# Context phases as generators, woven into the first retention projection

## The chip, the cores and the metric

One Trainium2 chip, all 8 cores. Each core runs the same program on its own two of the 16 batches (NB = 2); no data passes between cores. The time is the device time of the slowest core in microseconds.

## The reference

One layer with two branches. Cut to what matters here:

```python
h_c = modulate(rms_norm(ctx, g_pre), shift_c, scale_c)          # ctx: 256 tokens per batch
fc_in, fc_gate, qc, kc, vc, rc_gate = split(h_c @ w_in)
_, st_fwd, st_bwd = bidirectional_retention(qc, kc, vc, ..., zero_state)   # only the states are used

h = modulate(rms_norm(x, g_pre), shift, scale)                   # x: 2048 tokens per batch
f_in, f_gate, q, k, v, r_gate = split(h @ w_in)
ret, _, _ = bidirectional_retention(rotary(q), rotary(k), v, ..., st_fwd, st_bwd)
y = concat([fourier_branch(f_in, f_gate), gated_retention(ret, r_gate)]) @ w_out
out = x + gate * rms_norm(y, g_post)
```

The context is needed only for the two start states (per head 128 x 128) of each batch. `gate` comes from another product, of SiLU(c) with a third of `w_ada`.

## The kernel before, in words

The program is written as Python that records operations; each engine (PE, ACT, DVE, POOL, SP) executes its own operations in the order in which they were recorded, and the recorder adds the semaphore waits from the byte ranges and PSUM banks that operations touch. So the order of the code is the order of every queue, DMA issues included: SP issues the loads of x and ctx, the gate vectors, the stores of the gate product and the copy of x to the output; POOL issues the weights and the output stores.

For each of the two batches: phase A (norm, transpose, modulate x into `hT`), the Fourier phase, the retention phase, the output phase. In batch 0, between the Fourier and the retention phase, stand the two context phases (lines 991 to 993) and the gate part (995).

- `ctx_phase(b)` (608 to 642) loads two tiles of 128 tokens of ctx, and `norm_transpose` (538 to 606, here with ring=1, so in three steps one after the other) makes `hTc`: squares on ACT (line 564), an rsqrt chain of 14 small DVE operations (566), scaled copies on ACT and DVE (575, 577), 16 transposes on PE, modulated copies (587, 589). Then for each tile 64 matmuls of 128 columns for k and v (619 to 627), two decay products on DVE, one copy on ACT, and last 2 x 8 matmuls for the two states (634 to 642). 320 PE instructions in all for both batches.
- `gate_part()` (510 to 529) loads 8 pieces of `w_ada` on POOL's queue (`WADG`) and two vectors on SP's queue, makes two replicated copies on DVE (518), 4 x 8 matmuls of 512 columns, and stores the product of each batch (`ggw`, to `gg_scr`). Both stores read one buffer, so the second batch's products on DVE wait for the first store.
- `xcopy(b)` (933) is one DMA on SP's queue that copies x of the batch, 8.4 MB, from HBM to the output in HBM; the output phase adds to it. It waits for nothing.
- `retention_phase(b)` (749 to 924) has `proj(h)` (775), a generator of 20 steps: 16 tiles of 8 matmuls of 384 columns with a copy on ACT each, PSUM banks 0 to 3, and 4 gate blocks of 8 matmuls of 512 columns with a SiLU on ACT each. `adv(g, n)` (901) advances a generator by n steps. Head 0's projection is run alone (905), the others are woven into the work of the head before. Behind it `tail_rot` does the rotary products on DVE while PE does 12 tiles of the next projection.

Helpers record most operations, so that the profile's lines are theirs: L392 `mm` (matmuls), L403 `tr` (transposes), L409 `act`, L413 `tt`, L428 and L430 `cp`, L184 and L187 DMAs, L518 the replicated copies. In the rows R is the one SBUF tensor and ps the PSUM banks.

Of the kernel before, what the change touches and what calls it, by code (L numbers as in the profile page):

```python
# [258 lines left out]
def build_program(stages=("ctx", "A", "F", "R", "O"), nb=NB, dumps=(), lvl=99):  # L259
# [6 lines left out]
    ctx_d = din("ctx", [NB, LC, D])  # L266
# [23 lines left out]
    ps = [st.enter_context(nc.psum_tensor("ps%d" % i, [128, 512], F32)) for i in range(8)]  # L290
# [92 lines left out]
    S0b = [v32(o_S0 + b * 4096, 1024).rearrange("p (s h e) -> p s h e", s=2, h=4) for b in range(NB)]  # L383
# [42 lines left out]
    def cp(eng, out, in_):  # L426
        if eng == "act":
            S.op("act", lambda e: e.activation(out=out, in_=in_, func=ACTF.Copy), [in_], [out])  # L428
        else:
            S.op(eng, lambda e: e.tensor_copy(out=out, in_=in_), [in_], [out])  # L430
# [107 lines left out]
    def norm_transpose(src_tiles, row, dst, ntile, PA, GS=4, banks=None, tag="xt", ring=2, hook=None):  # L538
        o_xt = [PA.take(4096) for _ in range(ring * GS)]
        o_xn = [PA.take(2048) for _ in range(2)]  # L540
        o_junk = PA.take(2048) if ring == 2 else 0
        o_ssq2 = [PA.take(16) for _ in range(2)]
        o_var = PA.take(16)
        o_tA = PA.take(16)
        o_tB = PA.take(16)
        o_rs2 = [PA.take(16) for _ in range(2)]
        groups = list(range(0, ntile, GS))

        def ctxg(g0):
            gi_ = g0 // GS  # L550
            nt = min(GS, ntile - g0)
            bo = 4 * (gi_ % 2) if banks is None else banks
            return gi_, nt, bo, o_ssq2[gi_ % 2], o_rs2[gi_ % 2], GS * (gi_ % ring)

        def st1(g0):
            gi_, nt, bo, o_ssq, o_rs, so = ctxg(g0)
            ssq = v32(o_ssq, GS)
            S.op("dve", lambda e, ssq=ssq: e.memset(ssq, 0.0), [], [ssq])
            for t in range(nt):
                xt = v32(o_xt[so + t], 1024)  # L560
                o_ = S.dma("sp", "%s%d" % (tag, so + t), [(xt, src_tiles[g0 + t])], writes=[xt])
                if o_ is not None:
                    LASTX[0] = o_["tok"]
                act(v16(o_xn[t % 2], 1024) if ring == 1 else v16(o_junk, 1024), xt, ACTF.Square, accum_out=ssq[:, t:t + 1])
            ts("dve", v32(o_var, GS), ssq, 1.0 / D, EPS, ALU.mult, ALU.add)
            rsqrt_chain(o_var, v32(o_rs, GS), o_tA, o_tB, GS)

        def st2(g0):
            gi_, nt, bo, o_ssq, o_rs, so = ctxg(g0)
            rs = v32(o_rs, GS)  # L570
            for t in range(nt):
                xt = v32(o_xt[so + t], 1024)
                xn = v16(o_xn[t % 2], 1024)
                if t % 2 == 0:
                    act(xn, xt, ACTF.Copy, scale=rs[:, t:t + 1])
                else:
                    ts("dve", xn, xt, rs[:, t:t + 1], None, ALU.mult)
                tr([(psb[bo + ic // 2][:, (ic % 2) * 512 + t * 128:(ic % 2) * 512 + (t + 1) * 128],
                     xn[:, ic * 128:(ic + 1) * 128]) for ic in range(8)])

        def st3(g0):
            gi_, nt, bo, o_ssq, o_rs, so = ctxg(g0)
            for ic in range(8):
                src = psb[bo + ic // 2][:, (ic % 2) * 512:(ic % 2) * 512 + nt * 128]
                dstv = dst[:, ic, g0 * 128:(g0 + nt) * 128]
                if (ic // 2) % 2 == 0:
                    act(dstv, src, ACTF.Identity, scale=aT[:, ic, row:row + 1], bias=shT[:, ic, row:row + 1])
                else:
                    ts("dve", dstv, src, aT[:, ic, row:row + 1], shT[:, ic, row:row + 1], ALU.mult, ALU.add)

        if ring == 2 and len(groups) > 1:
            st1(groups[0])
            for k, g0 in enumerate(groups):
                st2(g0)
                if k + 1 < len(groups):
                    st1(groups[k + 1])
                if k == 0 and hook is not None:
                    hook()
                st3(g0)
                yield g0  # L600
        else:
            for g0 in groups:
                st1(g0)
                st2(g0)
                st3(g0)
                yield g0

    def ctx_phase(b):
        PA = Arena(P0 + 37248)
        o_hTc = PA.take(8 * 256 * 2)  # L610
        hTc = v16(o_hTc, 2048).rearrange("p (k n) -> p k n", k=8)
        o_kf = [PA.take(1024) for _ in range(2)]
        o_kb = [PA.take(1024) for _ in range(2)]
        o_v = [PA.take(1024) for _ in range(2)]
        for _ in norm_transpose([ctx_d[b, t * 128:(t + 1) * 128, :] for t in range(2)], 2, hTc, 2, PA, GS=2, ring=1):
            pass
        for t in range(2):
            kb_, vb_ = ps[4 + 2 * t], ps[5 + 2 * t]
            items = []
            for h in range(4):  # L620
                for ic in range(8):
                    items.append((kb_[:, h * 128:(h + 1) * 128], hTc[:, ic, t * 128:(t + 1) * 128],
                                  W(ic, 1024 + h * 384 + 128, 1024 + h * 384 + 256), ic == 0, ic == 7))
                for ic in range(8):
                    items.append((vb_[:, h * 128:(h + 1) * 128], hTc[:, ic, t * 128:(t + 1) * 128],
                                  W(ic, 1024 + h * 384 + 256, 1024 + h * 384 + 384), ic == 0, ic == 7))
            mm(items)
            kf, kbv, vv = v16(o_kf[t], 512), v16(o_kb[t], 512), v16(o_v[t], 512)
            tf = KT[:, 2, :, :] if t == 0 else KT[:, 0, :, :]
            tb = KT[:, 1, :, :] if t == 0 else KT[:, 3, :, :]  # L630
            tt("dve", kf.rearrange("p (h d) -> p h d", h=4), kb_[:, :].rearrange("p (h d) -> p h d", h=4), tf, ALU.mult)
            tt("dve", kbv.rearrange("p (h d) -> p h d", h=4), kb_[:, :].rearrange("p (h d) -> p h d", h=4), tb, ALU.mult)
            cp("act", vv, vb_[:, :])
        for s in range(2):
            items = []
            for h in range(4):
                for t in range(2):
                    kk = v16(o_kf[t] if s == 0 else o_kb[t], 512)
                    items.append((ps[s][:, h * 128:(h + 1) * 128], kk[:, h * 128:(h + 1) * 128],
                                  v16(o_v[t], 512)[:, h * 128:(h + 1) * 128], t == 0, t == 1))  # L640
            mm(items)
            cp("act", S0b[b][:, s, :, :], ps[s][:, :].rearrange("p (h e) -> p h e", h=4))

    A_BASE = P0 + 41408

# [100 lines left out]
            else:  # L746
                G_(1)

    def retention_phase(b):
        PA = Arena(P0)  # L750
        o_qkv0 = PA.take(16 * 384 * 2)
        qkvs = [v16(o_qkv0, 16 * 384).rearrange("p (t c) -> p t c", t=16),
# [22 lines left out]
        def proj(h):  # L775
            qkv, sgT = qkvs[h % 2], sgTs[h % 2]
            for t in range(16):
                pq = ps[t % 4] if t < 12 else ps[t % 2]
                mm([(pq[:, 0:384], hT[:, ic, t * 128:(t + 1) * 128], W(ic, 1024 + h * 384, 1024 + (h + 1) * 384),
                     ic == 0, ic == 7) for ic in range(8)])  # L780
                cp("act", qkv[:, t, :], pq[:, 0:384])
                yield
            for tg in range(4):
                pg = ps[tg % 2]
                mm([(pg[:, :], W(ic, 2560 + h * 128, 2560 + (h + 1) * 128), hT[:, ic, tg * 512:(tg + 1) * 512],
                     ic == 0, ic == 7) for ic in range(8)])
                act(sgT[:, tg * 512:(tg + 1) * 512], pg[:, :], ACTF.Silu)
                yield
# [113 lines left out]
            for _ in range(n):  # L902
                next(g, None)

        for _ in proj(0):
            pass
        for h in range(4):
            nxt = proj(h + 1) if h + 1 < 4 else iter(())
# [68 lines left out]
    def drain(gen):  # L977
        for _ in gen:
            pass
# [7 lines left out]
    for b in range(nb):  # L987
        if "F" in stages:
            fourier_phase(b)
        if b == 0:  # L990
            if "ctx" in stages:
                for bb in range(nb):
                    ctx_phase(bb)
            if lvl >= 3:
                gate_part()
        if "O" in stages:
            xcopy(b)
        if "R" in stages:
            retention_phase(b)
        if "O" in stages:  # L1000
            drain(out_phase(b))
        if b + 1 < nb and "A" in stages:
            drain(phase_A(b + 1, base=P0 + 37504, ring=1))
            load_R1()
# [49 lines left out]
```

How the kernel before makes its waits and increments, by code:

```python
        def run(engine_name, eng):  # L173
            for o in self.eng_ops[engine_name]:
                for (kind, key, val) in o["waits"]:
                    v = self.eng_ops[key][val]["count"] if kind == "e" else val
                    eng.wait_ge(sems[(kind, key)], v)
                if o["kind"] == "op":
                    ins = o["fn"](eng)
                    if o["signal"]:
                        ins.then_inc(sems[("e", engine_name)], 1)
                else:
                    for (out_ap, in_ap) in o["pairs"]:
                        eng.dma_start(out=out_ap, in_=in_ap, **o["kw"]).then_inc(sems[("d", o["semkey"])], 16)
            if engine_name == "sp":
                for k, v in final_dma.items():
                    eng.wait_ge(sems[("d", k)], v)
```

## Time and profile before

| | |
|---|---|
| median of 3 runs | 1229.93 us (1228.99 to 1230.06) |
| profiled execution | 1236.27 us |
| its span, slowest core (5) | 1234.4 us |
| spans of the 8 cores | 1220.2 to 1234.4 us |
| granted TensorE clock, mean of a core | 0.815 to 0.849 |
| busy PE / DVE / ACT / POOL | 769.0 / 536.0 / 548.1 / 148.3 us |
| DMA | 79.36 MB, mean 64 GB/s |

The span runs from the first to the last instruction of a core. The profile and the trace come from one execution, on its slowest core; a group of instructions is named by line, engine, operation and shapes. Granted clock is the share of 2.4 GHz that TensorE got.

### The profile page before, as it was taken

How to read it: one execution, taken by the hardware profiler on the slowest of the kernel's cores; microseconds unless marked ns; L12 is line 12 of the kernel's file. 1: busy time of each engine (PE TensorE's matmuls, PEld its weight loads, DVE VectorE, ACT ScalarE, POOL GpSimd, SP SyncE). 2: the span in 40 equal slices, each digit the busy share in tenths (PEclk: the TensorE clock that was granted, in tenths of full speed). 3: DMA queues.
4: the chain of work that ended last, by engine and by line, in shares of the span. 5: the costliest groups of instructions: out<-in, count | busy, mean ns of one | idle time of the engine just before them, and what ended most of it. 6: DMA issues, size and time to landing. Idle time of an engine off the chain costs nothing.

```text
span 1234.4 us, 18281 instructions; the slowest of 8 cores (1220.2 to 1234.4 us)
## 1 busy us (share of the span) xinstructions
PE 769.0 (62%) x5144; PEld 474.7 (38%) x5144; DVE 536.0 (43%) x1353; ACT 548.1 (44%) x1182; POOL 148.3 (12%) x381
## 2 busy tenths in 40 slices
PE   0135879845998696448822113778699968735970
PEld 0123546535555454234302112545455544413420
DVE  2134444433325656672343301444434556576242
ACT  1265636423245545254634512636435453634532
POOL 3012000100002303031120000000002030322121
PEclk9997878756899898768965566989989989857995
DMA  8999000050790000515856794000000000040467
GB/s 131 234 224 117 13 1 18 13 125 1 136 166 6 1 2 1 86 53 86 133 92 160 161 151 88 1 1 1 1 1 2 1 2 1 19 69 1 63 95 116
DMA packets 33714, 79.36 MB, mean 64 GB/s; under 512 B 15696, under 2 KB 17232, under 8 KB 33104
## 3 DMA queue, kind: packets, MB, share of 16 engines
q0 software_dynamic: 26128, 39.16, 22.0%
q1 hardware_dynamic: 7488, 39.04, 13.5%
q8 instruction: 44, 0.72, 0.3%
q14 instruction: 54, 0.44, 0.1%
HBM read 82.75 MB, written 34.60 MB: 95 GB/s over the span
## 4 chain that ended last, share of the span: by engine, by line
PE 39%; DVE 21%; ACT 16%; issue 11%; DMA 8%; POOL 1%; DVEq 1%; SPq 1%; ACTq 0%; POOLq 0%
PE ps L392 35%; ACT R L428 10%; DVE R L685 6%; DVE R L413 5%; ACT R L409 5%; PE ps L403 4%; DVE R L424 4%; DMA R<-c_R 4%; DMA R<-x 3%; DVE R L420 2%; DVE R L717 1%; DVE R L859 1%; DVEq L177 1%; DMA R<-gnT 1%; ACT ps L409 1%
## 5 line engine op out<-in xcount | busy, mean ns | idle before, releaser
L392 PE MATMUL ps<-R 128*128 128x128 bf16 (+4 forms) x4344 | 703.3, 319 | 230.8 <-ACT R L428 101.6
L392 PEld LDWEIGHTS ps<-R 128*128 128x128 bf16 x4344 | 407.0, 109 | 510.5 <-issue 326.7
L428 ACT ACTIVATE R<-ps 128x384 bf16<-128x384 f32 (+5 forms) x764 | 357.0, 518 | 382.3 <-PE ps L392 242.6
L403 PE MATMUL ps<-R 128*128 128x128 bf16 x800 | 103.7, 279 | 198.4 <-ACT R L409 154.1
L413 DVE TENSOR_TENSOR R<-R 128x4 f32<-128x4 f32 (+6 forms) x424 | 134.4, 331 | 163.8 <-ACT ps L409 91.8
L403 PEld LDWEIGHTS ps<-R 128*128 128x128 bf16 x800 | 75.1, 128 | 212.4 <-issue 211.8
L409 ACT ACTIVATE R<-R 128x128 bf16<-128x128 bf16 (+4 forms) x132 | 88.1, 708 | 147.5 <-DVE R L424 63.7
L430 POOL CAST R<-R 128x128 bf16<-128x128 f32 x240 | 64.8, 293 | 546.7 <-DVE R L424 417.7
L685 DVE CAST R<-ps 128x512 bf16<-128x512 f32 x32 | 74.6, 2330 | 128.7 <-ACT R L428 73.2
L424 DVE SCALAR_TENSOR_TENSOR R<-R,ps 128x128 f32<-128x128 f32 x240 | 70.6, 344 | 68.2 <-PE ps L392 40.6
L413 DVE TENSOR_TENSOR R<-ps,R 128x512 bf16<-128x512 f32 (+1 forms) x76 | 50.5, 685 | 51.4 <-PE ps L392 48.5
L859 DVE BATCH_NORM_STATS2 R<-ps 128x6 f32<-128x128 f32 x128 | 38.1, 298 | 60.9 <-PE ps L392 51.3
L409 ACT ACTIVATE R<-ps 128x512 bf16<-128x512 f32 x64 | 47.9, 749 | 36.1 <-PE ps L392 36.1
L409 ACT ACTIVATE ps<-ps 128x512 f32<-128x512 f32 x64 | 37.3, 582 | 58.8 <-DVE R L953 53.5
L420 DVE TENSOR_SCALAR R<-R 128x4 f32<-128x4 f32 (+3 forms) x112 | 19.8, 180 | 75.6 <-ACT R L409 65.6
L424 DVE SCALAR_TENSOR_TENSOR R<-R 128x1024 f32<-128x1024 f32 (+3 forms) x53 | 43.4, 856 | 3.2 <-DVE R L413 0.2
L184 POOL DMA_DIRECT2D out<-R x32 | 27.2, 851 | 141.8 <-DVE R L424 133.8
L717 DVE CAST R<-ps 128x256 bf16<-128x256 f32 x64 | 27.1, 423 | 38.0 <-ACT R L428 24.7
L418 DVE TENSOR_SCALAR R<-R 128x1024 bf16<-128x1024 f32 (+4 forms) x43 | 19.0, 458 | 43.3 <-ACT R L409 23.5
L420 POOL TENSOR_SCALAR R<-R 128x128 bf16<-128x128 bf16 x64 | 27.6, 443 | 65.6 <-DVE R L424 65.6
L409 ACT ACTIVATE R<-ps,R 128x512 bf16<-128x512 bf16 (+1 forms) x40 | 26.2, 736 | 19.1 <-PE ps L403 14.2
L184 POOL DMA_DIRECT2D R<-w_ada x16 | 8.6, 605 | 141.5 <-PE ps L392 141.5
(28 smaller groups left out, 115.7 us busy)
## 6 DMA issues: line engine op xcount, KB each, us to landing
R<-x SPq DMA_DIRECT2D x32, 512.0 KB, 8.0
out<-R POOLq DMA_DIRECT2D x32, 512.0 KB, 10.5
R<-w_ada POOLq DMA_DIRECT2D x8, 512.0 KB, 26.4
R<-w_in POOLq DMA_DIRECT2D x2, 2048.0 KB, 42.2
R<-w_out POOLq DMA_DIRECT2D x2, 2048.0 KB, 17.2
R<-w_in POOLq DMA_DIRECT2D x12, 256.0 KB, 13.7
R<-c_R POOLq DMA_DIRECT2D x2, 1024.0 KB, 58.9
R<-ctx SPq DMA_DIRECT2D x4, 512.0 KB, 5.4
```

The source lines that it names most:

```text
L184: eng.dma_start(out=out_ap, in_=in_ap, **o["kw"]).then_inc(sems[("d", o["semkey"])], 16)
L392: ins = e.matmul(o, l, r, start=s0, stop=s1)
L403: ins = e.transpose(out=o, in_=i, identity=ident)
L409: S.op("act", lambda e: e.activation(out=out, in_=in_, func=func, **kw), [in_] + extra + (reads or []), [out] + ([kw["accum_out"]] if "acc ...
L413: S.op(eng, lambda e: e.tensor_tensor(out=out, in0=in0, in1=in1, op=op), [in0, in1], [out])
L420: S.op(eng, lambda e: e.tensor_scalar(out=out, in0=in0, scalar1=s1, scalar2=s2, op0=op0, op1=op1), rd, [out])
L424: S.op(eng, lambda e: e.scalar_tensor_tensor(out=out, in0=in0, scalar=sc, in1=in1, op0=op0, op1=op1), rd, [out])
L428: S.op("act", lambda e: e.activation(out=out, in_=in_, func=ACTF.Copy), [in_], [out])
L430: S.op(eng, lambda e: e.tensor_copy(out=out, in_=in_), [in_], [out])
L685: S.op("dve", lambda e, dstv=dstv, src=src: e.tensor_copy(out=dstv, in_=src), [src], [dstv])
L717: S.op("dve", lambda e, dstv=dstv, src=src: e.tensor_copy(out=dstv, in_=src), [src], [dstv])
L859: S.op("dve", lambda e, c=c, pO=pO: e.bn_stats(out=bn[:, c, :], in_=pO[:, 0:128]), [pO[:, 0:128]], [bn[:, c, :]])
```

## The change

Both context phases become one generator that `retention_phase` draws on while it runs the projection of head 0: two steps of the projection, one step of the context, and so on, until the context is done. A context phase yields after its norm, after each tile's k/v work and after each state. The gate part and `xcopy(0)` now come before the context. The context's transposes use PSUM banks 4 to 7 and its states banks 4 and 5.

```diff
-        for _ in norm_transpose([ctx_d[b, t * 128:(t + 1) * 128, :] for t in range(2)], 2, hTc, 2, PA, GS=2, ring=1):
-            pass
+        for _ in norm_transpose([ctx_d[b, t * 128:(t + 1) * 128, :] for t in range(2)], 2, hTc, 2, PA, GS=2, ring=1,
+                                banks=4):
+            yield
...
             cp("act", vv, vb_[:, :])
+            yield
         for s in range(2):
...
-                    items.append((ps[s][:, h * 128:(h + 1) * 128], kk[:, h * 128:(h + 1) * 128],
+                    items.append((ps[4 + s][:, h * 128:(h + 1) * 128], kk[:, h * 128:(h + 1) * 128],
...
-            cp("act", S0b[b][:, s, :, :], ps[s][:, :].rearrange("p (h e) -> p h e", h=4))
+            cp("act", S0b[b][:, s, :, :], ps[4 + s][:, :].rearrange("p (h e) -> p h e", h=4))
+            yield
...
-    def retention_phase(b):
+    def retention_phase(b, pre=None):
...
-        for _ in proj(0):
+        pg0 = proj(0)
+        if pre is not None:
+            while True:
+                adv(pg0, 2)
+                try:
+                    next(pre)
+                except StopIteration:
+                    break
+        for _ in pg0:
             pass
...
-        if b == 0:
-            if "ctx" in stages:
-                for bb in range(nb):
-                    ctx_phase(bb)
-            if lvl >= 3:
-                gate_part()
+        if b == 0 and lvl >= 3:
+            gate_part()
         if "O" in stages:
             xcopy(b)
         if "R" in stages:
-            retention_phase(b)
+            def both_ctx():
+                for bb in range(nb):
+                    yield from ctx_phase(bb)
+            retention_phase(b, pre=both_ctx() if (b == 0 and "ctx" in stages) else None)
```

How the queues change, SP first: the difference in its order of DMAs, from the last load of the constants to the loads of x of batch 1.

```order
 L184 DMA R<-gnT 128x4
 L184 DMA R<-x 128x1024 x16
-L184 DMA R<-ctx 128x1024 x4
 L184 DMA R<-b_gate 128x1024
 L184 DMA R<-g_post 128x1024
 L184 DMA gg_scr<-R 128x1024 x2
 L184 DMA out<-x 128x16384
+L184 DMA R<-ctx 128x1024 x4
 L184 DMA R<-gg_scr 128x1024
 L184 DMA R<-x 128x1024 x16
```

The four ctx loads moved from before the gate part's five DMAs and the copy of x to behind them.

PE, from the last Fourier products (the x8 of 512 columns) into the first context; transposes are L403, tiles of the projection 128x384, the gate part 32 of the x40.

```order
 L392 MATMUL ps<-R 128x256 x32
-L392 MATMUL ps<-R 128x512 x8
+L392 MATMUL ps<-R 128x512 x40
+L392 MATMUL ps<-R 128x384 x16
 L403 MATMUL ps<-R 128x128 x16
-L392 MATMUL ps<-R 128x128 x144
+L392 MATMUL ps<-R 128x384 x16
+L392 MATMUL ps<-R 128x128 x64
+L392 MATMUL ps<-R 128x384 x16
+L392 MATMUL ps<-R 128x128 x64
+L392 MATMUL ps<-R 128x384 x16
+L392 MATMUL ps<-R 128x128 x8
```

The gate part and two tiles now stand ahead of the first transposes, and two tiles (16 matmuls) behind every piece of the context.

ACT, around the norm of the second context: L428 are the copies of projection tiles (128x384) and of context results (128x512), L409 with 128x1024 two squares and a scaled copy.

```order
+L428 ACTIVATE R<-ps 128x384 x2
+L428 ACTIVATE R<-ps 128x512
+L428 ACTIVATE R<-ps 128x384 x2
+L428 ACTIVATE R<-ps 128x512
+L428 ACTIVATE R<-ps 128x384 x2
 L409 ACTIVATE R<-R 128x1024 x3
 L409 ACTIVATE R<-ps,R 128x256 x4
-L428 ACTIVATE R<-ps 128x512 x4
```

The copies of two projection tiles now stand directly ahead of the squares.

## Rows read from the trace of the kernel before

**Rows 1.** The page: busy time of each engine, and the chain's shares by engine.
```profile
PE 769.0 (62%) x5144; PEld 474.7 (38%) x5144; DVE 536.0 (43%) x1353; ACT 548.1 (44%) x1182; POOL 148.3 (12%) x381
...
PE 39%; DVE 21%; ACT 16%; issue 11%; DMA 8%; POOL 1%; DVEq 1%; SPq 1%; ACTq 0%; POOLq 0%
```

**Rows 2.** Windows, core 5: span, busy us (count) of PE, PEld, DVE, ACT, POOL, clock, DMA share, GB/s.
```profile
257.00:308.50 51.50, 26.57 (x320) 25.31 (x321) 16.25 (x53) 15.44 (x26) 0.00 (x0) 0.62 0.13 44
308.50:317.00 8.50, 8.49 (x33) 3.58 (x34) 2.77 (x4) 0.00 (x0) 0.00 (x0) 0.81 0.15 62
317.00:342.00 25.00, 25.00 (x129) 13.80 (x128) 6.88 (x12) 7.37 (x15) 0.00 (x0) 0.81 0.86 147
...
27.00:80.00 53.00, 10.76 (x192) 10.01 (x192) 15.13 (x68) 20.19 (x33) 0.00 (x0) 1.00 1.03 229
```

**Rows 3.** Timeline of PE, core 5: start, us, instruction, count [idle before <- releaser].
```profile
253.25 3.57 PE L392 MATMUL ps<-R 128*128 128x512 bf16 x8 [3.90 <-ACT R L428]
266.07 1.86 PE L403 MATMUL ps<-R 128*128 128x128 bf16 x16 [9.24 <-ACT R L409]
270.33 10.36 PE L392 MATMUL ps<-R 128*128 128x128 bf16 x128 [2.39 <-ACT R L409]
281.64 1.28 PE L392 MATMUL ps<-R 128*128 128x128 bf16 x16 [0.95 <-DVE R L413]
291.31 1.86 PE L403 MATMUL ps<-R 128*128 128x128 bf16 x16 [8.39 <-ACT R L409]
...
308.51 58.86 PE L392 MATMUL ps<-R 128*128 128x512 bf16 x289 [1.00 <-ACT R L428]
```

**Rows 4.** Timeline of DVE and ACT, core 5: Fourier's last product, a square, gate copies.
```profile
256.94 0.69 DVE L413 TENSOR_TENSOR R<-ps,R 128x512 bf16<-128x512 f32 x1 [0.16 <-PE ps L392]
...
259.04 1.06 ACT L409 ACTIVATE R<-R 128x1024 bf16<-128x1024 f32 x1
...
306.59 1.48 DVE L518 COPY R<-R 128x1024 bf16<-128x1024 bf16 x2
```

**Rows 5.** Timeline of SP's DMA issues, core 5: second context's loads, first copy of x.
```profile
265.90 0.80 SPq L184 DMA_DIRECT2D R<-ctx  x2
...
320.60 0.64 SPq L184 DMA_DIRECT2D out<-x  x1
```

**Rows 6.** DMA issues in short windows: KB each, median us from issue to landing.
```profile
out<-x SPq DMA_DIRECT2D x1, 54.8
...
R<-w_ada POOLq DMA_DIRECT2D x8, 256.0 KB, 10.1
R<-ctx SPq DMA_DIRECT2D x2, 512.0 KB, 5.4
...
R<-w_in POOLq DMA_DIRECT2D x1, 2048.0 KB, 17.9
```

**Rows 7.** Batch 1's copy (SP's issue, its landing), and the table c_R (chain, PE).
```profile
694.17 0.53 SPq L184 DMA_DIRECT2D out<-x  x1
...
out<-x SPq DMA_DIRECT2D x1, 62.4
...
713.21 45.17 DMA R<-c_R
...
758.51 6.65 PE L392 MATMUL ps<-R 128*128 128x256 bf16 x31 [39.30 <-DMA R<-c_R]
```

**Rows 8.** DMA issues of the first microseconds: first and last of SP's eight.
```profile
R<-c_ident SPq DMA_DIRECT2D x1, 64.0 KB, 2.2
...
R<-gnT SPq DMA_DIRECT2D x1, 2.0 KB, 13.8
```

**Rows 9.** Windows, core 5, behind PE's wait for c_R, columns as in rows 2.
```profile
757.00:770.00 13.00, 11.33 (x66) 7.80 (x66) 4.72 (x2) 6.41 (x7) 0.00 (x0) 0.76 0.01 1
770.00:780.00 10.00, 8.03 (x56) 5.84 (x56) 4.64 (x2) 6.71 (x10) 0.00 (x0) 1.00 0.01 2
```

**Rows 10.** Core 7: span and clock, PE's timeline, SP's issue of the copy.
```profile
core 7: 1227.0 us, clock 0.822
...
250.27 3.57 PE L392 MATMUL ps<-R 128*128 128x512 bf16 x8 [3.94 <-ACT R L428]
...
304.14 50.54 PE L392 MATMUL ps<-R 128*128 128x512 bf16 x289 [1.00 <-ACT R L428]
...
315.47 0.64 SPq L184 DMA_DIRECT2D out<-x  x1
```

More of the change, by code:

```diff
@@ L998, in build_program @@
         if "R" in stages:
-            retention_phase(b)
+            def both_ctx():
+                for bb in range(nb):
+                    yield from ctx_phase(bb)
+            retention_phase(b, pre=both_ctx() if (b == 0 and "ctx" in stages) else None)
+        elif b == 0 and "ctx" in stages:
+            for bb in range(nb):
+                drain(ctx_phase(bb))
         if "O" in stages:
```

## The prediction

> **What bounds the kernel now.** I read the page's busy shares and its chain first. TensorE (PE) is busy for 769.0 us of the 1234.4 us span and has 39% of the chain; VectorE (DVE), ScalarE (ACT), "issue" and DMA share the rest [rows 1]. No engine bounds the whole; each stage has its own limit, so the change is read in its own stretch: from the end of the Fourier phase of batch 0 to the end of the first head's projection.
>
> The windows show that the stretch 257.0 to 308.5 us, the two context phases, is slack on every engine: PE works 26.6 of 51.5 us, DVE 16.3, ACT 15.4, DMA share 0.13. In the gate part and in the projection PE is busy without a gap, 8.49 of 8.50 us and 25.0 of 25.0 us, at a granted clock of 0.81 [rows 2]. PE's timeline gives the gaps of the context phases by size. Ahead of each pair of transposed tiles PE waits for the norm: 9.24 us the first time, 8.39 us the second. The other waits are small: 2.39 us ahead of the k/v products, 0.95 us ahead of the state products, the same two (2.18 and 0.95) in the second context, and 1.00 us ahead of the gate part [rows 3]. That is 25.1 us in seven gaps, and it is all that this interleaving could win.
>
> **The change, part by part.** (1) *Small gaps.* Projection tiles now stand between the norm, the k/v and the state products. A tile takes 384 columns x 8, 1.575 us at 0.81 (128 matmuls of 16 tiles fill the window of 25.0 us, with one more record), so two take 3.15 us, more than any of the small gaps. They go: 2.39 + 0.95 + 2.18 + 0.95 + 1.00 = -7.5 us.
>
> (2) *The norm gaps stay.* The generator yields only after a whole norm (squares, rsqrt chain, scaled copies, transposes, modulated copies), and the two tiles that come before it in program order also have their ACT copies ahead of the squares in ACT's queue, which the order rows of ACT show. So the squares can't start before PE has finished those two tiles, and PE has nothing else to do until the transposes. The second context's gap stays at about 8.4 us. The first one becomes part (3).
>
> (3) *The context loads move behind the copy of x.* Before, SP issued the first context's loads early (its ctx tiles were there when ACT wanted them: no DMA stands at that gap), and the second pair at 265.90, 20 us ahead of use. The copy of x into the output (8.4 MB from HBM to HBM) followed much later, at 320.60 [rows 5]. Now SP's order is: the two gate vectors, the two gate stores, the copy, and only then the four ctx loads. All are on SP's queue. What a load behind such a copy takes is not in this trace; the bounds are:
> - From below: a ctx load alone lands 5.4 us after its issue [rows 6].
> - From above: it waits for the whole copy, which lands 54.8 us after its issue the first time [rows 6], and 62.4 us the second [rows 7].
> - Nearest row: the R1 table (c_R), on POOL's queue and so not even behind the copy in its own queue, was issued at 713.21, 19.0 us after the second copy at 694.17. It landed after 45.17 us, at 758.4; the copy landed at 694.17 + 62.4 = 756.6. PE stood 39.30 us for it [rows 7]. The table's megabyte got through only as the copy ended.
> - On SP's own queue at the start, eight small loads are issued 0.4 us apart; the first lands after 2.2 us, the last, of 2 KB, after 13.8 us [rows 8]: the last one waits for those in front.
>
> I take the upper case: the ctx loads land just behind the copy. The page "DMA: Bandwidth & Descriptors" of the Trainium skill (section "Queues, rings and completion order") says that each DMA engine takes the descriptors of one ring in order but alternates between the queues. By that the loads start only behind the copy, as I take it; for c_R its alternation would let one expect a landing long before the copy's, and the trace says otherwise, so alternating does not help much beside this copy.
>
> The times, on core 5, the slowest:
> - The Fourier phase's last product on DVE ends at 256.94 + 0.69 = 257.6; the first copy for the gate part (half of 1.48) ends near 258.5 [rows 4]. The gate weights are issued by POOL from 241.85 and land 10.1 us after issue [rows 6], the last at about 256; 1 MB of gate vectors is now beside them. So the gate part starts between 258.5 and 262; I take 260.
> - Before, the copy was issued 320.60 - 308.51 = 12.1 us after the gate part's start [rows 3, 5]: now at 272.1. It lands at 272.1 + 54.8 = 326.9.
> - Two ctx tiles, 1.05 MB: at the 229 GB/s that the loads of x reach in the last of the windows [rows 2], 4.6 us more: 331.5.
> - From the start of the second square (259.04) to the transposes (266.07) it takes 7.0 us [rows 3, 4]: transposes at 338.5. PE has done gate part and two tiles by 260 + 8.5 + 3.15 = 271.7: **a wait of about 67 us**.
> - What PE then has left: 320 instructions of 128 columns (17.1 us at 2.4 GHz), 14 tiles (17.9 us), 4 gate blocks of 8 x 512 columns (6.8 us): 41.8 us at full clock. The clock behind a long wait is seen in batch 1, where PE waited for c_R: 0.76 in the first 13 us, then 1.00 [rows 9]. With that, 9.9 us of work in the first 13, and 31.9 at about 0.95 = 33.6; 46.6 us, plus the norm gap of 8.4: 55.0 us. The first projection ends at 393.5.
> - Before, it ended at 308.51 + 42.1 = 350.6 (8.5 gate, 25.2 tiles, 8.4 gate blocks). **Difference +42.9 us.** Rope and decay on DVE (12.1 us) are hidden before and after, by 12 tiles of the next projection.
>
> Core 7, like most of the others, had the full clock there: its 289 matmuls from the gate part on took 50.54 us against 58.86 [rows 3, 10]. Core 7: the gate part at 304.14, the copy 11.3 us later, the last Fourier products 3.0 us earlier than on core 5 (250.27 against 253.25, each 3.57 us) [rows 3, 10]. Its gate part now starts at 257.0, copy at 268.3, landed 323.1, ctx 327.7, transposes 334.7, end of projection 389.7. Before: 304.14 + 34.1 (gate part, 16 tiles and 4 gate blocks, 81920 columns at 2.4 GHz) = 338.3. Difference +51.4 us on 1227.0, so 1278.4; core 5 comes to 1234.4 + 42.9 = 1277.3. The slowest of the eight should be near 1279, that is +44.6 us.
>
> (4) *Cover lost or gained.* The copy ran beside projections; now it runs beside an idle PE. The projections had no DMA to wait for, so nothing is given back. What follows is the same order, later by the same amount; nothing in it waited for the first copy. Other banks for the context transposes (4 to 7) and state products (4, 5) cost nothing: they keep them off the projection's 0 to 3.
>
> The profiled execution took 1236.27 us (span 1234.4), the median of the runs is 1229.93, 6.3 lower. I put the difference on the median: 1229.93 + 44.6 = **1274.5 us**.
>
> **Rivals.**
> - *A, the loads pass the copy.* They land as when alone, 5.4 us: 272.8 + 5.4 = 278.2, transposes at 285.2, projection done at 340.2 on core 5, 10.4 us earlier; on core 7 268.9 + 5.4 + 7.0 + 55.0 = 336.3, 2.0 us earlier. The slowest core is then core 3 or 7 near 1226: -8.4 us, **1221.5 us, faster**. It decides if the loads land within 15.8 us of issue on core 5 (350.6 - 55.0 - 7.0 - 272.8). For it: the loads are small, and the copy moved only 150 GB/s, under what loads reach. Against it: c_R and the 2 KB load. The same section of the Trainium skill says that completion is not first-in-first-out per issuing engine, which leaves this rival open; that is for writes of descriptors in flight, and no run here shows one passing. Chance 0.06.
> - *B, the loads share.* They land after some 17.9 us, what 2 MB on POOL's queue takes beside other traffic [rows 6]: transposes at 297.7, end at 352.7, +2.1 us on core 5, +10.6 on core 7: the slowest near 1238.5, **1234 us**. Against it: c_R, which did not get its share. Chance 0.06.
> - *C, no change.* The copy does not bite and the norm gaps eat the gain: the 25.1 us of gaps come back as 8.4 + about 15 behind the gate part. Chance 0.02.
> - *D, within the forecast's case, worse.* The copy takes 62.4 us (+7.6), and the clock on the slow cores stays at the 0.62 and 0.81 of before (57.1 instead of 46.6 us of work, +10.5): +61 us, 1291.
>
> **How the numbers follow.** Held behind the copy: 0.86, predicted time 1274.5. Its lower end: the loads land 45.2 us after issue like c_R (13.5 us earlier): 1261. Upper end: D, 1291. The range 1260 to 1291 leaves out A, B and C (0.14). A measurement here tells 0.2% (2.5 us) from no change. Faster 0.06, same 0.02, slower 0.92.
>
> **What would show it.** In the new profile: PE idle for about 67 us ahead of the first context transposes, put down to DMA R<-ctx or to ACT behind it; a copy out<-x issued near 272 and landing near 327, ctx loads with 55 to 60 us to landing; a second gap near 8.4 us; no small gaps; a granted clock near 0.95 in the projection behind the wait. I am wrong if the ctx loads land within 20 us of issue, if the gate part starts much later than 262, or if the stretches behind the projection change by more than a few us.

## The result, and the profile after

The changed kernel takes 1279.75 us (median of 8 runs, 1271.7 to 1283.04), the kernel before 1229.75 in the same runs. The ratio is 1.0402, 95% interval 1.0378 to 1.0426: **50 us slower**. The forecast was 1274.5 (+44.6), in a range of 1260 to 1291. Each experiment below has its own runs of the kernel before beside it, and the ratios, though not the medians, leave out the few executions in which one half of the cores ran at a lower clock.

The profiled execution took 1281.09 us; the page is that of core 7, span 1279.1 us (the cores: 1262.5 to 1279.2). Its busy times and its chain stand against [rows 1]:

```profile
PE 750.2 (59%) x5144; PEld 463.8 (36%) x5144; DVE 535.2 (42%) x1353; ACT 546.8 (43%) x1182; POOL 148.4 (12%) x381
...
PE 36%; DVE 21%; ACT 16%; issue 11%; DMA 8%; another core or an unknown queue 5%; POOL 1%; DVEq 1%; ACTq 0%; SPq 0%; POOLq 0%
```

The work is the same; what is new is 5% of the chain, some 60 us, that the page can't name. The same stretch on PE's timeline (start, us, instruction, count, idle before it and its releaser), core 7, to be read beside [rows 3, 10]:

```profile
251.68 3.57 PE L392 MATMUL ps<-R 128*128 128x512 bf16 x8 [3.81 <-ACT R L428]
263.19 11.47 PE L392 MATMUL ps<-R 128*128 128x512 bf16 x48 [7.93 <-DMA R<-w_ada]
343.03 1.87 PE L403 MATMUL ps<-R 128*128 128x128 bf16 x16 [68.37 <-ACT R L409]
344.69 23.23 PE L392 MATMUL ps<-R 128*128 128x384 bf16 x224
376.26 1.86 PE L403 MATMUL ps<-R 128*128 128x128 bf16 x16 [8.35 <-ACT R L409]
377.92 36.86 PE L392 MATMUL ps<-R 128*128 128x384 bf16 x305
```

Three waits are left where there were seven: 7.93 us for the gate weights (new), 68.37 us ahead of the first transposes (9.24 before), 8.35 us ahead of the second (8.39 before). The small ones are gone. PE's 68.37 us is put down to ACT; ACT's own timeline names what ACT waited for:

```profile
275.09 0.49 ACT L428 ACTIVATE R<-ps 128x384 bf16<-128x384 f32 x1 [1.03 <-PE ps L392]
335.15 1.06 ACT L409 ACTIVATE R<-R 128x1024 bf16<-128x1024 f32 x1 [59.57 <-DMA R<-ctx]
```

It is the first square, on a ctx tile that had not landed. SP's issues of that stretch, and (from the DMA view of two microseconds around them) how long the copy and the first load took to land:

```profile
270.28 7.47 SPq L184 DMA_DIRECT2D gg_scr<-R  x2
277.81 0.64 SPq L184 DMA_DIRECT2D out<-x  x1
278.50 1.07 SPq L184 DMA_DIRECT2D R<-ctx  x2
...
R<-ctx SPq DMA_DIRECT2D x1, 512.0 KB, 56.5
out<-x SPq DMA_DIRECT2D x1, 56.0
```

The copy landed at 277.81 + 56.0 = 333.8, the load at 278.5 + 56.5 = 335.0, about 1.2 us later. The same 512 KB took 5.4 us when nothing stood in front [rows 6].

The windows, with columns as in [rows 2], show the wait, the context woven into the projection, and the projection's end:

```profile
275.00:343.00 68.00, 0.00 (x0) 0.00 (x1) 5.39 (x21) 3.94 (x6) 0.00 (x0) 0.52 0.82 147
343.00:378.00 35.00, 26.62 (x257) 19.92 (x258) 7.18 (x25) 12.47 (x23) 0.00 (x0) 0.84 0.09 31
378.00:398.00 20.00, 20.00 (x201) 13.88 (x199) 8.68 (x18) 7.37 (x14) 0.00 (x0) 0.96 0.00 1
```

While nothing computes, the DMA engines are 0.82 busy with the copy. Before, that copy was issued at 320.60 [rows 5] and ran beside PE's full stretch [rows 2].

### The profile page after: what moved, and what is told of

Its sections match the earlier page's. It is cut to its first block, busy times and chain, and to the rows that moved or that the text cites. A ratio compares the mean times of both kernels' runs of the same rounds, so it can differ in the third digit from the quotient of the medians.

```text
span 1279.1 us, 18279 instructions; the slowest of 8 cores (1262.5 to 1279.2 us)
## 1 busy us (share of the span) xinstructions
PE 750.2 (59%) x5144; PEld 463.8 (36%) x5144; DVE 535.2 (42%) x1353; ACT 546.8 (43%) x1182; POOL 148.4 (12%) x381
## 4 chain that ended last, share of the span: by engine, by line
PE 36%; DVE 21%; ACT 16%; issue 11%; DMA 8%; another core or an unknown queue 5%; POOL 1%; DVEq 1%; ACTq 0%; SPq 0%; POOLq 0%
PE ps L392 31%; ACT R L428 9%; DVE R L688 6%; ACT R L409 6%; DVE R L413 5%; PE ps L403 5%; DVE R L424 4%; DMA R<-c_R 3%; DMA R<-x 2%; DVE R L420 2%; DMA R<-w_ada 1%; DVE R L862 1%; DVE R L720 1%; DVEq L177 1%
## 5 line engine op out<-in xcount | busy, mean ns | idle before, releaser
L392 PE MATMUL ps<-R 128*128 128x384 bf16 (+4 forms) x4344 | 683.6, 312 | 235.9 <-ACT R L428 107.8
L392 PEld LDWEIGHTS ps<-R 128*128 128x128 bf16 x4344 | 394.7, 107 | 508.5 <-issue 313.7
L428 ACT ACTIVATE R<-ps 128x384 bf16<-128x384 f32 (+5 forms) x764 | 356.5, 515 | 378.4 <-PE ps L392 243.1
L403 PE MATMUL ps<-R 128*128 128x128 bf16 x800 | 105.6, 282 | 256.6 <-ACT R L409 212.7
L413 DVE TENSOR_TENSOR R<-R 128x4 f32<-128x4 f32 (+5 forms) x424 | 134.3, 331 | 142.2 <-ACT ps L409 91.4
L403 PEld LDWEIGHTS ps<-R 128*128 128x128 bf16 x800 | 76.5, 130 | 270.0 <-issue 269.7
L409 ACT ACTIVATE R<-R 128x128 bf16<-128x128 bf16 (+4 forms) x132 | 87.9, 707 | 200.3 <-DVE R L424 63.4
L409 ACT ACTIVATE ps<-ps 128x512 f32<-128x512 f32 x64 | 37.2, 582 | 59.5 <-DVE R L964 53.6
L409 ACT ACTIVATE R<-ps 128x512 bf16<-128x512 f32 x64 | 47.8, 748 | 34.7 <-PE ps L392 34.7
L409 ACT ACTIVATE R<-ps,R 128x512 bf16<-128x512 bf16 (+1 forms) x40 | 26.1, 732 | 19.4 <-PE ps L403 14.4
L424 DVE SCALAR_TENSOR_TENSOR R<-ps,R 128x512 bf16<-128x512 bf16 x32 | 23.4, 746 | 4.7 <-PE ps L403 4.4
## 6 DMA issues: line engine op xcount, KB each, us to landing
R<-w_out POOLq DMA_DIRECT2D x2, 2048.0 KB, 16.5
R<-c_R POOLq DMA_DIRECT2D x2, 1024.0 KB, 57.7
```

The costliest lines, as they stand in the source:

```text
L392: ins = e.matmul(o, l, r, start=s0, stop=s1)
L403: ins = e.transpose(out=o, in_=i, identity=ident)
L409: S.op("act", lambda e: e.activation(out=out, in_=in_, func=func, **kw), [in_] + extra + (reads or []), [out] + ([kw["accum_out"]] if "acc ...
L413: S.op(eng, lambda e: e.tensor_tensor(out=out, in0=in0, in1=in1, op=op), [in0, in1], [out])
L424: S.op(eng, lambda e: e.scalar_tensor_tensor(out=out, in0=in0, scalar=sc, in1=in1, op0=op0, op1=op1), rd, [out])
```

## Experiments

**Theory:** in the changed kernel the ctx loads stand behind the copy of x on SP's queue and wait for all of it. **Rivals:** the weaving itself costs the time; the gate part or the norm does; or the copy holds every queue, not only its own.

### Order alone, without the weaving

```diff
 # the kernel before
-            if "ctx" in stages:
-                for bb in range(nb):
-                    ctx_phase(bb)
             if lvl >= 3:
                 gate_part()
         if "O" in stages:
             xcopy(b)
+        if b == 0 and "ctx" in stages:
+            for bb in range(nb):
+                ctx_phase(bb)
```

> The kernel before with only the order changed: gate part, copy of x, then both contexts one after the other, not woven. Theory (the ctx loads wait behind the copy on SP's queue): PE waits some 65 us for the first transposes; against the changed kernel the small gaps come back (7.5 us) and two tiles are no longer under the wait (3 us): 1288 to 1293 us. Rival (the weaving itself costs the time, through other banks or order on ACT): near 1230.

Measured 1296.9 us, ratio 1.0528 (1.0506 to 1.0549). The order of the queue alone makes the kernel slower by 66 us; there is no weaving in it. PE's first transposes waited as long as in the changed kernel:

```profile
342.28 1.87 PE L403 MATMUL ps<-R 128*128 128x128 bf16 x16 [68.78 <-ACT R L409]
```

The weaving takes 17 us off again (1296.9 to 1279.75), some 7 us more than the 10.5 I had counted, so that the result lies 4 us above the expected range. In the stretch itself the count holds: the first state work on PE starts at 424.9 on the slowest core here and at 414.7 in the changed kernel, 10.2 us apart. PE's wait for c_R then ends 14.2 us apart (816.6 against 802.5). The excess arises behind this stretch and is left unexplained.

### The copy behind both contexts

```diff
 # the changed kernel
-        if "O" in stages:
+        if "O" in stages and b > 0:
             xcopy(b)
...
                 for bb in range(nb):
                     yield from ctx_phase(bb)
+                xcopy(0)
```

> The changed kernel with the first copy of x issued behind both contexts. Theory: ctx loads land some 5 us after issue, transposes start about 52 us earlier, near 291: 1226 to 1231 us. Rival (weaving costs the time): stays at 1275 to 1282. Rival (the loads wait for the gate part's stores or the norm chain): 1260 or more.

Measured 1232.94 us, ratio 1.0022 (1.0008 to 1.0036): 47 us come back, from one line's place. It stands slightly above the expected 1226 to 1231. PE's timeline in the profiled run, core 6:

```profile
263.90 1.01 PE L392 MATMUL ps<-R 128*128 128x512 bf16 x2 [7.42 <-DMA R<-w_ada]
...
292.11 1.87 PE L403 MATMUL ps<-R 128*128 128x128 bf16 x16 [16.54 <-ACT R L409]
...
324.02 2.09 PE L403 MATMUL ps<-R 128*128 128x128 bf16 x16 [8.29 <-ACT R L409]
```

The weaving without the queue's mistake wins nothing: 7.4 + 16.5 + 8.3 = 32 us of waits against 25 before [rows 3]. What the small gaps gave back (7.5 us) is paid for the gate weights, whose landing the contexts used to cover, and for ctx loads issued only behind the gate stores. ACT's first square waited 7.69 us for them.

### Half of the copy ahead

The changed kernel, with rows 0 to 1023 copied ahead of the ctx loads and rows 1024 to 2047 behind both contexts:

```diff
-    def xcopy(b):
+    def xcopy(b, r0=0, r1=L):
-        o = S.dma("sp", "xcopy%d" % b, [(out_d[b, :, :], x_d[b, :, :])])
+        o = S.dma("sp", "xcopy%d" % b, [(out_d[b, r0:r1, :], x_d[b, r0:r1, :])])
...
-            xcopy(b)
+            xcopy(b, 0, L // 2 if b == 0 else L)
...
                 for bb in range(nb):
                     yield from ctx_phase(bb)
+                xcopy(0, L // 2, L)
```

> The changed kernel with half of the first copy (1024 rows, 4.2 MB) ahead of the ctx loads and half behind both contexts. Theory: the wait goes by the bytes in front, so half the copy's 54.8 us go: 1250 to 1255 us, ctx landing some 30 us after issue. Rival (any copy in front costs a fixed stall, or the rate is shared): 1275 or more, or below 1235.

Measured 1255.96 us, ratio 1.0197 (1.0173 to 1.0221). The DMA view: the half copy and the two loads behind it.

```profile
R<-ctx SPq DMA_DIRECT2D x2, 512.0 KB, 30.8
out<-x SPq DMA_DIRECT2D x1, 27.9
```

The loads landed as expected; the time lies 1 us above its range. The wait goes by the bytes in front: 0, half and the whole copy give 1232.9, 1256.0 and 1279.8 us.

### The first pair of loads early

The changed kernel, with the first two ctx loads issued ahead of the gate part and the second pair left behind the copy:

```diff
+        if b == 0:
+            c0 = ctx_phase(0)
+            next(c0)          # the two loads of ctx alone
         if b == 0 and lvl >= 3:
             gate_part()
...
-                    yield from ctx_phase(bb)
+                    yield from (c0 if bb == 0 else ctx_phase(bb))
```

> The changed kernel with only the first pair of ctx tiles loaded ahead of the gate part; the second pair is issued where it was, on SP's queue behind the copy. Theory: first transposes near 285 instead of 343, then a wait for the second pair until the copy has landed (near 333), second transposes near 344: 1242 to 1250 us. Rival (the wait of the changed kernel was for something else, the gate part or the norm): within 10 us of 1280.

Measured 1249.44 us, ratio 1.0151 (1.0131 to 1.0171), as expected. PE's two norm waits, core 7:

```profile
284.16 1.86 PE L403 MATMUL ps<-R 128*128 128x128 bf16 x16 [10.85 <-ACT R L409]
...
341.45 2.03 PE L403 MATMUL ps<-R 128*128 128x128 bf16 x16 [32.73 <-ACT R L409]
```

The wait moved to the second pair and ended where it had ended before, with the copy. So neither the gate part nor the norm was what the first transposes waited for.

### Two queues

In one kernel the copy goes to POOL's queue, in the other the ctx loads do:

```diff
 # copy on POOL's queue
-        o = S.dma("sp", "xcopy%d" % b, [(out_d[b, :, :], x_d[b, :, :])])
+        o = S.dma("pool" if b == 0 else "sp", "xcopy%d" % b, [(out_d[b, :, :], x_d[b, :, :])],
+                  deps=[GGTOK[1]] if b == 0 else [])
```

> The changed kernel with the first copy of x on POOL's queue, issued once the second gate product is stored (about the same moment as before); ctx loads stay on SP's. If only the order within SP's queue holds the loads: they land in 5 to 15 us, 1228 to 1240 us. If the copy's packets hold the DMA engines whatever the queue, as the table c_R suggests: the loads land 40 us or more after issue, 1265 to 1282 us. I lean to the second, 6 to 4.

```diff
 # ctx loads on POOL's queue
-                o_ = S.dma("sp", "%s%d" % (tag, so + t), [(xt, src_tiles[g0 + t])], writes=[xt])
+                o_ = S.dma("pool" if tag == "xt" else "sp", "%s%d" % (tag, so + t), [(xt, src_tiles[g0 + t])], writes=[xt])
```

> The changed kernel with the four ctx loads on POOL's queue; the copy of x stays on SP's. POOL's queue is empty then, so its ctx loads wait for nothing but their buffers: they are issued ahead of the gate part's weights or just behind them, long before the copy, and only the second pair (issued once the first has been read) can meet the copy. If a copy that has started holds loads whatever the queue: the first pair is in time, the second lands with the copy's end near 333, transposes of the second context near 341: 1243 to 1255 us. If only the order within one queue matters: no wait for the second pair, 1222 to 1232 us.

Measured 1252.35 us (ratio 1.0179, 1.0159 to 1.0199) and 1250.18 us (1.0148, 1.0123 to 1.0173). The second lies in its first range, 1243 to 1255. The first lies in neither of its two ranges, because I had overlooked something: the copy's issue waited for the second gate store to land and so came at 281.24, behind the first pair of loads (276.94). They landed first; only the second pair met a copy under way. The first rows are of that kernel (landing times in a window from 270 us, and POOL's issue), the last two of the kernel with the ctx loads on POOL's queue (landing in a window from 260 us; PE):

```profile
R<-ctx SPq DMA_DIRECT2D x4, 512.0 KB, 27.9
...
out<-x POOLq DMA_DIRECT2D x1, 58.4
...
281.24 0.54 POOL L184 DMA_DIRECT2D out<-x  x1 [37.00 <-DMA gg_scr<-R]
```

```profile
R<-ctx POOLq DMA_DIRECT2D x2, 512.0 KB, 47.0
...
340.65 2.03 PE L403 MATMUL ps<-R 128*128 128x128 bf16 x16 [31.89 <-ACT R L409]
```

In the first kernel the four loads took from 7.2 to 47.9 us to land. Either way round, loads on the other queue, issued behind a copy that has started, land with its end. To stand behind the copy in its own queue is thus not the only thing that can hold them.

### Rows of 4 KB

The copy's DMA joins 16 rows into one piece of 64 KB (in a window inside it, 64 packets move 4.19 MB). If another queue is held because each turn of the copy moves 64 KB, a copy in short pieces should let it through. Every second row of x, 128 rows per DMA, can't be joined:

```diff
-        o = S.dma("sp", "xcopy%d" % b, [(out_d[b, :, :], x_d[b, :, :])])
+        for t in range(NT):
+            sl = slice(t // 2 * 256 + t % 2, (t // 2 + 1) * 256, 2)
+            o = S.dma("sp", "xcopy%d" % b, [(out_d[b, sl, :], x_d[b, sl, :])])
```

With the first copy only, on the kernel with the ctx loads on POOL's queue:

> The kernel with the ctx loads on POOL's queue, its first copy of x now as 16 DMAs of 128 rows of 4 KB (every second row, so that rows don't join to 64 KB), on SP's queue as before. Theory: another queue's load is held because each turn of the copy moves 64 KB; with 4 KB rows the second pair lands within 20 us of issue instead of 47, the second transposes wait 8 to 12 us instead of 32: 1224 to 1234 us. Rival (the engines are simply full until the copy ends): second pair still 40 us or more, 1243 to 1255.

With both copies, on the kernel before:

> The kernel before with both copies of x as 16 DMAs of 4 KB rows. Theory (64 KB turns of the copy held the table c_R): c_R lands 15 to 25 us after issue instead of 45, PE's wait of 39 us falls to 10 to 20: 1203 to 1213 us. Rival (the engines are full until the copy ends): 1226 to 1234.

With the first copy only, on the changed kernel:

> The changed kernel with only the first copy in 4 KB rows, still ahead of the ctx loads on SP's queue. Theory (a queue's DMAs are taken in order, whatever their packets): the loads still wait for the whole copy, 1268 to 1290 us, by how fast the copy in rows is. Rival (small rows let later requests of the same queue in): 1228 to 1250.

Measured: 1228.47 us (0.9986, 0.9971 to 1.0000) for the first, some 20 us under the same kernel with 64 KB pieces; **1206.58 us** (0.9813, 0.979 to 0.9836) for the second; 1281.45 us (1.043, 1.0414 to 1.0446) for the third. All three lie in the ranges expected of them. From each: the landing of the second pair of ctx loads (the median of 15.7 and 22.5 us); PE behind the table c_R, with the DMA view from 680 to 760 us; the first square of the third kernel, with the DMA view from 297 to 299 us. The table landed after 22.6 us against 45.17 [rows 7].

```profile
R<-ctx POOLq DMA_DIRECT2D x2, 512.0 KB, 19.1
```

```profile
724.13 2.72 PE L392 MATMUL ps<-R 128*128 128x256 bf16 x12 [16.71 <-DMA R<-c_R]
...
out<-x SPq DMA_DIRECT2D x16, 512.0 KB, 36.9
...
R<-c_R POOLq DMA_DIRECT2D x1, 1024.0 KB, 22.6
```

```profile
333.17 1.06 ACT L409 ACTIVATE R<-R 128x1024 bf16<-128x1024 f32 x1 [61.30 <-DMA R<-ctx]
...
out<-x SPq DMA_DIRECT2D x1, 512.0 KB, 36.9
R<-ctx SPq DMA_DIRECT2D x1, 512.0 KB, 35.6
```

So two things hold loads behind a copy, and the three kernels tell them apart. On its own queue a load waits for all bytes in front, whatever the pieces. PE's first square waited 61.30 us here and 59.57 with 64 KB. The last piece of the copy was issued at 295.00 and landed at 331.9; the ctx load behind it was issued at 297.53, because SP was busy with the 16 issues until then, and landed at 333.1.

On another queue a load takes turns with the copy, and the size of the copy's turn decides. The packets of both queues show it. Here is what the copy's queue (q1) and POOL's queue with the ctx loads (q0) moved, packets and MB: first from 294 to 330 us with 64 KB pieces, then from 299 to 305 us with 4 KB rows.

```profile
q1 hardware_dynamic: 95, 6.23, 94.2%
q0 software_dynamic: 87, 0.36, 5.0%
```

```profile
q1 hardware_dynamic: 197, 0.70, 48.6%
q0 software_dynamic: 190, 0.71, 42.4%
```

Both times the packets go about one for one, but in the first kernel a packet of the copy holds sixteen times the bytes. An estimate from these counts agrees with the 47 us: the two loads are 288 packets (18 for each of the 16 engines), the copy is 128 pieces of 64 KB (8 for each), so that its pieces run out before the loads do.

The Trainium skill says so in "DMA: Bandwidth & Descriptors", section "Queues, rings and completion order": the engines take one ring's descriptors in order, and alternate between rings packet by packet. These runs agree with both halves; with 64 KB pieces the second half is worth next to nothing to the loads (47.0 us), with 4 KB rows they landed 28 us sooner (19.1 us). The section counts some 9 to 17 descriptors to a packet; in these traces a turn is one packet of the profile, whatever its size.

A rival is that a copy cut into 16 DMAs is handed over bit by bit, so that a load on another queue has fewer bytes in front of it. The kernel before with rows speaks against it: when c_R was issued (701.39), 14 of the 16 DMAs had been, and seven of them, issued from 687.4 to 696.2, landed from 725.3 to 745.6, behind c_R at 724.0. One thing stays open: with either size the first packet of a load on the other queue moved only 8 to 11 us after its issue.

### A kernel that beats both

What the runs point to: all ctx loads during the Fourier phase (the second pair into the area of the Fourier weights, which are no longer read), the copy behind both contexts, and the norms out of PE's way. The first attempt records squares, rsqrt chains and the first scaled copies behind the gate part's replicated copies:

```diff
+            c0, c1 = ctx_phase(0), ctx_phase(1)
+            next(c0)                                            # loads
+            next(c1)
+            gate_part(norms=lambda: (next(c0), next(c1)),       # squares and chains, ahead of the products
+                      trs=lambda: next(c0))                     # first transposes, between its two batches
...
-                bank = ps[1 + b * 2 + half]
+                bank = ps[b * 2 + half]
```

> What the findings point to: copy of x behind both contexts; both contexts' ctx tiles loaded during the Fourier phase (second pair in the area of the Fourier weights, no longer read); squares, rsqrt chains and scaled copies recorded between the gate part's replicated copies and its products, so that they run while PE waits for the gate weights; first transposes inside the gate part (which uses banks 0 to 3). Theory: both norm gaps (16.5 and 8.3 us in the kernel with the copy behind) go, against its 1233: 1205 to 1212 us. Rival (ACT or DVE becomes the limit in this stretch): 1218 or more.

Measured 1225.14 us, ratio 0.9962 (0.9945 to 0.9978): faster than before, but a miss by 13 us and more. PE's timeline, core 7, says where:

```profile
262.59 5.40 PE L392 MATMUL ps<-R 128*128 128x512 bf16 x16 [7.79 <-DVE R L413]
267.82 0.61 PE L403 MATMUL ps<-R 128*128 128x128 bf16 x8
274.35 1.01 PE L403 MATMUL ps<-R 128*128 128x128 bf16 x8 [5.92 <-DVE R L418]
...
328.37 27.75 PE L392 MATMUL ps<-R 128*128 128x128 bf16 x194 [8.31 <-issue]
```

The second half of the first transposes waited for a scaled copy that stood behind the gate products in DVE's queue: the rival held, an engine's order had become the limit. And 8.31 us, in the middle of the copy, PE waited for nothing that the profile shows. The second attempt moves the squares ahead of the Fourier phase's last products and each scaled copy directly behind its chain:

```diff
+                if hook is not None:      # in the Fourier phase of batch 0, last half
+                    hook()                # squares of both contexts
                 G_(1)
...
+            gate_part(norms=lambda: (next(c0), next(c0), next(c1), next(c1)), trs=lambda: next(c0))
```

> The kernel with the norms early, with its squares now ahead of the Fourier phase's last products and the scaled copies directly behind each rsqrt chain, so that the first transposes don't wait for a copy on DVE behind the gate products (5.9 us) and the second don't wait for ACT (1.8 and 1.6 us). Theory: 1215 to 1221 us against 1225. Rival (the wait moves to the copy in flight, whose stretch has 8 us in which PE waits for nothing shown): 1222 to 1227.

Measured 1216.63 us, ratio 0.9902 (0.9885 to 0.9918), as expected. Then the same kernel with both copies in 4 KB rows:

> The kernel with the squares in the Fourier phase and both copies of x in 4 KB rows. The two gains lie in different places (context of batch 0; table c_R in batch 1) and should add: 1216.6 - 23.4 = 1193 us; if the 8 us in which PE stood in front of an instruction not yet there, beside the copy, also go, 1185. Expected 1184 to 1197 us. Rival (rows of 4 KB crowd the projections' stretch or the output phase): above 1200.

Measured **1191.55 us**, ratio 0.9695 (0.9681 to 0.9708), 3.0% under the kernel before and in its range. The two gains add (1216.63 - 23.4 = 1193.2). The unexplained wait shrank as well; core 3 of the kernel with 64 KB pieces, then core 7 of the one with 4 KB rows:

```profile
317.90 27.95 PE L392 MATMUL ps<-R 128*128 128x128 bf16 x195 [6.44 <-issue]
```

```profile
312.48 26.51 PE L392 MATMUL ps<-R 128*128 128x128 bf16 x195 [1.78 <-issue]
```

## Why the prediction was right, and where its sum was off

- **The mechanism** (part 3) held: the ctx loads land 1.2 us behind the copy. Forecast 55 to 60 us from issue to landing, measured 56.5. Rivals A and B fell, and for the reason given (c_R). But the reading of c_R was only half right. It was on another queue, and what held it was the size of the copy's pieces; it says little about a load on the copy's own queue, which is held whatever the pieces. Nor does c_R speak against alternating, as I had read it: from 724 to 753 us of the kernel before, the copy moved 64 packets and c_R's queue 67. They took turns, and the copy's turns were 64 KB.
- **The norm gaps stay** (part 2): 8.4 us forecast, 8.35 measured. **The small gaps go** (part 1): they did.
- **The start of the gate part** was mis-sized: 257.0 on core 7 by my estimate, 263.2 in the trace. I gave the last of the eight pieces of weights the 10.1 us that were the median of all eight; in the kernel before it took 13.0 us on core 5 and on core 7. And I took the 1 MB of gate vectors beside them for little; now the last piece landed 18.75 us after its issue (the chain of waits names it, below). The kernel before hid this under the contexts. About 1.4 us of the difference is a Fourier phase that ended later in this run.

```profile
244.20 18.75 DMA R<-w_ada
```

- **Gate part to copy:** 11.3 us assumed on core 7, 277.81 - 263.19 = 14.6 measured. The first gate store was issued 7.1 us behind the part's start, against 5.3 before: behind the new wait the granted clock was 0.63 in the first 5 us of the part, against 1.00 before. And this store took 4.1 us to land, against 2.6; DVE's second batch waited 4.28 us for it, against 2.80.
- **The copy** took 56.0 us, not 54.8, and from its landing to the transposes it took 9.3 us, not 11.6, as the second ctx tile landed 2.5 us behind the copy and not 4.6. Together the first transposes came at 343.0 instead of 334.7.
- **The work behind the wait:** 55.0 us forecast, some 55 measured: 208 matmuls of this work follow from 377.9 on, and 201 of them lie in the window that ends at 398. The granted clock was 0.84 and then 0.96.
- **"Nothing is given back"** (part 4) was not quite so. On core 7 the first state work on PE started 60.0 us later than before (414.7 against 354.7), PE's wait for c_R ended 56.4 us later, the span ended 52.2 us later. The mean clock from 760 us on was 0.83, against 0.81 from 700 us on before. That the clock made the difference is likely, not shown.

- **From span to median:** the errors inside, +8.3 us ahead of the transposes and -8 us behind the projection, nearly cancel; that the sum came so near is in part luck. The slowest spans of the two profiled executions differ by 1279.2 - 1234.4 = 44.8 us, against 44.6 forecast. The medians differ by 50.0: the execution profiled before lay 6.3 us above its median, the one after 1.3. The last step, to put the difference of two executions on the median, is where the missing 5 us are.

## What to carry to other kernels

When work is moved in the code, read the order of every queue that it issues on, and ask what large transfer it now stands behind: a load costs its bytes plus all bytes in front of it on its queue. A bulk copy that nobody waits for belongs behind the small loads, and in short pieces, so that loads on other queues get through. And a phase that is moved away may have been the cover of another wait, here of the gate weights.

## What was not expected of the hardware

- A copy from HBM to HBM in 64 KB pieces held loads on a different queue, on the slowest core of each kernel, until 38 to 48 us after their issue; in 4 KB pieces 16 to 23 us. The kernel before had this cost all along, 39.30 us at the table c_R in batch 1 [rows 7], and becomes 23 us faster when its copies are cut finer.
- The copy in pieces is hardly slower in the whole (57.7 us from the first issue to the last landing in the changed kernel with rows, against 56.0), but its 16 issues kept SP for 33.03 us in batch 1, where one issue took 0.53:

```profile
682.71 33.03 SPq L184 DMA_DIRECT2D out<-x  x16
```

- Beside the copy in 64 KB pieces PE stood 2.0 to 8.6 us before dense runs of 128-column matmuls, on every core of the two kernels with early norms, with nothing awaited; with 4 KB rows it was 2.1 to 3.4 us on four cores and under 2 us on the rest. The page "Runtime: NRT & Kernel Launch" of the Trainium skill, section "Instruction fetch mechanics", says that an engine's instructions are fetched in blocks by its own DMA queue. That these fetches wait for the copy's pieces fits the traces. In each of the 19 waits of over 1.5 us of this kind between 280 and 345 us in those two kernels, a packet of 16 KB on the queue that the profile calls "instruction" (q8) ended within the wait, and PE went on 0.8 to 1.4 us behind its end. The wait of 8.31 us, which ended at 328.37, has it from 325.2 to 327.0 (core 7, DMA view from 325 to 326 us):

```profile
q8 instruction: 1, 0.02, 10.9%
```

  That section calls the cost of such a fetch mostly hidden; here, if it is the fetch, it was not. No run tested it by itself.
